# Block 1's gated delta rule: from four tiles of 128 tokens, solved and carried forward per direction, to eight chunks of 64 with both directions in step

## What was changed

The tile's two halves are now chunks of their own. The sixth level and the second product of the fifth (`pd`) are gone, u and w are taken by 64x64 products from the halves, and the recurrence has 8 steps that both directions take together. The key, query and decay products are made for 64x64 blocks, and the decay is handled for both directions in one go. The level masks are multiplied into the lower blocks by GpSimd, once a level and ahead of the product; y is copied from PSUM by ScalarE, where VectorE masked it before. GpSimd also takes the multiplication by beta. The attention's products stand behind the second product of a level instead of ahead of it, and the order of the mix products at the end is new.

```diff
-        RECUR = {(1, 5): [("so", 0, 0, 0)],
-                 (2, 2): [("so", 0, 1, 1), ("ws", 1, 0, 1)], (2, 3): [("so", 1, 0, 1), ("ws", 1, 1, 0)], (2, 4): [("so", 1, 1, 0)],
-                 (3, 1): [("ws", 2, 0, 2)], (3, 2): [("so", 2, 0, 2)],
-                 "end": [("open", 0, EARLY[:2]), ("ws", 2, 1, 3), ("ws", 3, 0, 3), ("open", 0, EARLY[2:]),
-                         ("so", 2, 1, 3), ("so", 3, 0, 3), ("open", 1, EARLY[:2]), ("ws", 3, 1, 2), ("open", 1, EARLY[2:]),
-                         ("so", 3, 1, 2), ("open", 2, EARLY), ("open", 3, EARLY[:3])]}
-        MIX_AT = {(3, 2): (0, EARLY[:4]), (3, 3): (1, EARLY[:4]), (3, 4): (0, EARLY[4:]), (3, 5): (1, EARLY[4:]), (3, 6): (2, EARLY)}
-        FIRST_VALUES = {(1, 4): (0, 0), (2, 1): (1, 1)}
+        RECUR = {(2, 1): [("so", 0)], (2, 2): [("ws", 1)], (2, 3): [("so", 1)], (2, 4): [("ws", 2)], (2, 5): [("so", 2)],
+                 (3, 1): [("ws", 3)], (3, 2): [("so", 3)],
+                 "end": [("mix", 2, EARLY[4:]), ("mix", 3, EARLY[4:]), ("ws", 4), ("mix", 0, EARLY[4:]), ("mix", 1, EARLY[4:]),
+                         ("so", 4), ("open", 2, EARLY[4:]), ("open", 3, EARLY[4:]), ("ws", 5), ("open", 0, EARLY[:3]),
+                         ("so", 5), ("open", 0, EARLY[3:]), ("ws", 6), ("open", 1, EARLY[:2]), ("so", 6), ("open", 1, EARLY[2:4]),
+                         ("ws", 7), ("open", 1, EARLY[4:]), ("so", 7)]}
+        MIX_AT = {(3, 2): ("mix", 2, EARLY[:4]), (3, 3): ("mix", 3, EARLY[:4]), (3, 4): ("mix", 0, EARLY[:4]), (3, 5): ("open", 2, EARLY[:4])}
+        MIX_BEHIND = {(3, 4): ("mix", 1, EARLY[:4]), (3, 5): ("open", 3, EARLY[:4])}
...
+            def decay_rows(t):
+                o = banks.new(("gb", t))
+                pe.wait_ge(*banks.free(("gb", t)))
+                for d in range(2):
+                    for h in range(H):
+                        for b in HALVES:
+                            last = mm(o[b, 256 * d + HD * h:256 * d + HD * h + HD], g_log[b, t, d, h:h + 1].to_broadcast([HD, HD]),
+                                      K("half_tri")[b, HD * d:HD * d + HD], start=True, stop=True)
+                last.then_inc(banks.when_full(("gb", t)), 1)
 
...
             def solve_left(t, lv):
                 o = banks.new(("y", t, lv))
                 pe.wait_ge(*banks.free(("y", t, lv)))
+                pe.wait_ge(masked_ready, LAST * t + lv)
                 if lv == 1:
-                    pe.wait_ge(g_then_turned, 1 + TURNS * t + 1)
+                    pe.wait_ge(inverse_turned, LAST * t + 1)
                 else:
                     pe.wait_ge(*banks.read_out(("p", t, lv - 1)))
-                low = lowers[t % 2]
-                if lv < LAST:
-                    for d in range(2):
-                        for h in range(H):
-                            for b in HALVES:
-                                last = mm(o[b, 256 * d + HD * h:256 * d + HD * h + HD], low[b, d, h, b], invT[t % 2][b, d, h, :], start=True, stop=True)
-                else:
+                low = masked(t, lv)
+                for d in range(2):
                     for h in range(H):
...
             def solve_right(t, lv):
                 o = banks.new(("p", t, lv))
                 pe.wait_ge(*banks.free(("p", t, lv)))
                 pe.wait_ge(*banks.read_out(("y", t, lv)))
-                if 1 < lv < LAST:
-                    pe.wait_ge(g_then_turned, 1 + TURNS * t + lv)
-                elif lv == LAST:
-                    pe.wait_ge(*banks.read_out(("pd", t, LAST - 1)))
-                if lv == LAST:
-                    for h in range(H):
-                        for d in range(2):
-                            b = HALVES[d]
-                            last = mm(o[b, HD * h:HD * h + HD], inv[t % 2][b, d, h, :], across[t % 2][b, h, :], start=True, stop=True)
-                    last.then_inc(banks.when_full(("p", t, lv)), 1)
-                    return
+                pe.wait_ge(inverse_turned, LAST * t + lv)
                 for d in range(2):
                     for h in range(H):
                         for b in HALVES:
                             last = mm(o[b, 256 * d + HD * h:256 * d + HD * h + HD], inv[t % 2][b, d, h, :], turned[t % 2][b, d, h, :], start=True, stop=True)
                 last.then_inc(banks.when_full(("p", t, lv)), 1)
-                if lv < LAST - 1:
-                    return
-                o = banks.new(("pd", t, lv))
-                pe.wait_ge(*banks.free(("pd", t, lv)))
+
+            def values_and_keys(t):
+                far = banks.new(("uwB", t))
+                pe.wait_ge(*banks.free(("uwB", t)))
+                pe.wait_ge(*banks.read_out(("p", t, LAST)))
                 for d in range(2):
+                    o = banks.new(("uwA", t, d))
+                    pe.wait_ge(*banks.free(("uwA", t, d)))
+                    pe.wait_ge(vk_ready, G(t, d) + 1)
+                    for h in range(H):
+                        for b in range(2):
+                            n0 = HD * (h // 2)
+                            to = o[hpart(h), 256 + n0:256 + n0 + HD] if b == h % 2 else far[hpart(h), 128 * d + n0:128 * d + n0 + HD]
+                            last_w = mm(to, vk[d][HALVES[b], 1, h, :], invT[t % 2][HALVES[b], d, h, :], start=True, stop=True)
+                    if d == 1:
+                        last_w.then_inc(banks.when_full(("uwB", t)), 1)
                     for h in range(H):
                         for b in HALVES:
-                            last = mm(o[b, 256 * d + HD * h:256 * d + HD * h + HD], turned[t % 2][b, d, h, :], inv[t % 2][b, d, h, :], start=True, stop=True)
-                last.then_inc(banks.when_full(("pd", t, lv)), 1)
-
...
-                pe.wait_ge(full_ready, t + 1)
-                for d in range(2):
-                    o = banks.new(("uw", t, d))
-                    pe.wait_ge(*banks.free(("uw", t, d)))
-                    pe.wait_ge(*banks.read_out(("p", t, LAST)))
-                    pe.wait_ge(vk_ready, G(t, d) + 1)
-                    for h in range(H):
-                        mm(o[:, HD * h:HD * h + HD], full[t % 2][:, d, h, :], vk[d][:, 0, h, :], start=True, stop=True)
-                    for h in range(H):
-                        last = mm(o[hpart(h), 256 + P * (h // 2):256 + P * (h // 2) + P], vk[d][:, 1, h, :], full[t % 2][:, d, h, :], start=True, stop=True)
-                    last.then_inc(banks.when_full(("uw", t, d)), 1)
+                values_and_keys(t)
+            pe.wait_ge(*banks.read_out(("mixT", 2)))
             for kind, *at in RECUR["end"]:
...
+            def copy_solved(t):
+                copy_out(("uwB", t), w_of(t)[:, :, 1], lambda o: o[:, 0:256].rearrange("p (d g n) -> p d g n", d=2, g=2))
+                for d in range(2):
+                    key = ("uwA", t, d)
+                    act.wait_ge(*banks.full(key))
+                    o = banks.tile(key)
+                    act.activation(w_of(t)[:, d, 0], o[:, 256:384].rearrange("p (g n) -> p g n", g=2), ACT.Copy).then_inc(act_step, 1)
+                    act.wait_ge(act_step, act_steps())
+                    for b in range(2):
+                        u = u_of(STEP_OF[(d, t, b)])[HALVES[b]]
+                        act.activation(u, o[HALVES[b], 0:256].rearrange("p (h n) -> p h n", h=H), ACT.Copy).then_inc(act_step, 1)
+                        act.wait_ge(act_step, act_steps())
+                    act.sem_inc(banks.when_read(key), 1)
 
...
             for t in range(4):
                 for lv in range(1, LAST + 1):
-                    if t < 3 and lv in (2, 4):
-                        decay_exps(t + 1, lv // 2 - 1)
+                    copy_out(("y", t, lv), turned[t % 2], lambda o: o.rearrange("p (d h n) -> p d h n", d=2, h=H))
                     attend(n)
...
+            def lower_rows(t):
                 for par in range(2):
                     dve.wait_ge(*banks.read_out(("kk", t, par)))
-                dve.wait_ge(decay_masked, G(t, d) + 1)
-                low = lowers[t % 2][:, d]
-                if t > 1:
-                    dve.wait_ge(*banks.full(("uw", t - 2, d)))
-                V.tensor_tensor(low, kk_sb, emat, ALU.mult).then_inc(dve_step, 1)
-                dve.wait_ge(dve_step, dve_steps())
-                V.tensor_tensor(low, low, beta[:, t, d, :].unsqueeze(2).to_broadcast([P, H, P]), ALU.mult).then_inc(dve_step, 1)
+                dve.wait_ge(decay_masked, t + 1)
+                V.tensor_tensor(lowers[t % 2], kk_sb.unsqueeze(1).to_broadcast([P, 2, H, HD]), emat, ALU.mult).then_inc(dve_step, 1)
                 dve.wait_ge(dve_step, dve_steps())
                 dve.sem_inc(lower_ready, 1)
 
...
+            def new_values(s):
+                for d in range(2):
+                    dve.wait_ge(*banks.read_out(("uwA", CHUNK_AT[s][d][0], d)))
+                two = lambda o, at: o[:, at:at + P].rearrange("p (g n) -> p g n", g=2)
+                for par in range(2):
+                    dve.wait_ge(*banks.full(("ws", s, par)))
```

(199 more changed lines are left out.)

449 lines of the change are left out of this document (200 added, 249 removed).

## The computation

```python
DN_CHUNK = 64
def chunk_gated_delta(q, k, v, g, beta, s0):
    ...
    gc = jnp.cumsum(chunks(g), axis=-1)
    decay = jnp.exp(jnp.where(incl, gc[..., :, None] - gc[..., None, :], -jnp.inf))
    kb = kc * bc[..., None]
    lower = jnp.where(strict, jnp.einsum('bnhid,bnhjd->bnhij', kb, kc) * decay, 0.0)
    t_inv = lax.linalg.triangular_solve(eye + lower, ..., left_side=True, lower=True, unit_diagonal=True)
    u = t_inv @ (vc * bc[..., None])
    w = t_inv @ (kb * jnp.exp(gc)[..., None])
    qk = jnp.where(incl, jnp.einsum('bnhid,bnhjd->bnhij', qc, kc) * decay, 0.0)
    q_dec = qc * jnp.exp(gc)[..., None]
    k_dec = kc * jnp.exp(gc[..., -1:] - gc)[..., None]
    g_last = jnp.exp(gc[..., -1])
    def step(s, xs):
        u_i, w_i, qk_i, qd_i, kd_i, gl_i = xs
        v_new = u_i - jnp.einsum('bhcd,bhde->bhce', w_i, s)
        o_i = jnp.einsum('bhcd,bhde->bhce', qd_i, s) + jnp.einsum('bhcj,bhje->bhce', qk_i, v_new)
        s = s * gl_i[..., None, None] + jnp.einsum('bhcd,bhce->bhde', kd_i, v_new)
        return s, o_i
```

## Baseline

| | before |
|---|---|
| time, median of 3 (lowest to highest) | 2093.53 us (2090.22 to 2097.61) |
| time of the profiled execution | 2093.12 us |
| its span, mean granted TensorE clock | 2091.3 us, 0.903 |
| TensorE busy in the whole span | 1683.9 us (81%) |
| VectorE / ScalarE / GpSimd busy | 625.5 / 278.3 / 106.0 us |
| chain that ended last, by engine | PE 50%, DMA 41%, DVE 5% |
| first wait of MoE 1 on its weights in that chain | at 405.77 us |

### Its profile

The page is one execution under the profiler, slowest core; times in us unless marked ns, Lnnn a source line. Parts: engine busy times, 40 slices in busy tenths (PEclk is TensorE's granted clock), DMA queues, the critical chain, the costliest instruction groups (busy, mean ns, idle before and its releaser), DMA issues.

```text
span 2091.3 us, 25943 instructions
## 1 busy us (share of the span) xinstructions
PE 1683.9 (81%) x10346; PEld 859.7 (41%) x10346; DVE 625.5 (30%) x1223; ACT 278.3 (13%) x584; POOL 106.0 (5%) x137
## 2 busy tenths in 40 slices
PE   7998889866666666556666566999999999999997
PEld 3676778411111111111111112888888533333332
DVE  3888665300000000000000001575613422222222
ACT  3213330200000000000000001212520100000001
POOL 0023321100000000000000001010200000000000
PEclk9999989987787778888877877999999999999999
DMA  9861014999999999999999999477347999999996
GB/s 399 353 249 78 3 50 168 380 433 426 435 431 431 431 431 431 431 431 427 432 435 431 431 431 399 161 303 285 107 161 298 396 427 427 427 427 427 429 428 292
DMA packets 55057, 730.47 MB, mean 349 GB/s; under 512 B 6145, under 2 KB 6593, under 8 KB 11330
## 3 DMA queue, kind: packets, MB, share of 16 engines
q1 hardware_dynamic: 52848, 722.23, 82.4%
q10 hardware_dynamic: 2130, 7.14, 1.0%
HBM read 728.26 MB, written 1.09 MB: 349 GB/s over the span
## 4 chain that ended last, share of the span: by engine, by line
PE 50%; DMA 41%; DVE 5%; issue 2%; ACT 1%; POOL 1%; DVEq 0%; SPq 0%; ACTq 0%; POOLq 0%
DMA ring<-in_w_moe 40%; PE psum L939 9%; PE psum L1145 8%; PE psum L614 5%; PE psum L980 5%; PE psum L960 2%; PE psum L632 2%; PE psum L1295 2%; PE psum L1307 1%; PE psum L1458 1%; PE psum L1321 1%; PE psum L1838 1%; PE psum L1758 1%; PE psum L914 1%; PE psum L1784 1%
## 5 line engine op out<-in xcount | busy, mean ns | idle before, releaser
L614 PE MATMUL psum<-ring,main 128*32 128x512 f32 x2016 | 331.3, 818 | 186.8 <-DMA ring<-in_w_moe 179.3
L614 PEld LDWEIGHTS psum<-ring,main 128*32 128x32 f32 x2016 | 76.0, 143 | 430.9 <-DMA ring<-in_w_moe 225.1
L632 PE MATMUL psum<-ring,main 128*32 128x512 f32 x1000 | 149.6, 745 | 79.3 <-DMA ring<-in_w_moe 78.6
L674 DVE TENSOR_TENSOR main<-main,psum 128x512 f32<-128x512 f32 x16 | 11.0, 688 | 559.9 <-ACT main L695 559.9
L1145 PE MATMUL psum<-main,ring 128*128 128x256 f32 x768 | 169.3, 382 | 0.0
L939 PE MATMUL psum<-ring,main 128*64 128x512 f32 x688 | 153.8, 594 | 4.7 <-DMA ring<-in_w_moe 4.5
L1145 PEld LDWEIGHTS psum<-main,ring 128*128 128x128 f32 x768 | 146.6, 192 | 20.4 <-issue 0.5
L632 PEld LDWEIGHTS psum<-ring,main 128*32 128x32 f32 x1000 | 33.0, 127 | 176.8 <-DMA ring<-in_w_moe 108.7
L939 PEld LDWEIGHTS psum<-ring,main 128*64 128x64 f32 x688 | 48.6, 137 | 104.9 <-issue 92.5
L677 DVE TENSOR_TENSOR main<-psum,main 128x512 f32<-128x512 f32 x16 | 11.1, 692 | 246.2 <-PE psum L632 246.2
L695 ACT ACTIVATE main<-psum 128x512 f32<-128x512 f32 x16 | 9.6, 597 | 511.6 <-PE psum L614 511.6
(11 more groups left out here) (510 smaller groups left out, 2020.4 us busy)
## 6 DMA issues: line engine op xcount, KB each, us to landing
ring<-in_w_moe SPq DMA_DIRECT2D x70, 4096.0 KB, 23.7
ring<-in_w_moe SPq DMA_DIRECT2D x105, 2048.0 KB, 22.7
main<-in_w_moe SPq DMA_DIRECT2D x20, 2048.0 KB, 29.4
ring<-in_w_in SPq DMA_DIRECT2D x34, 1024.0 KB, 6.6
main<-in_w_moe SPq DMA_DIRECT2D x33, 1024.0 KB, 19.8
ring<-in_w_mod_t SPq DMA_DIRECT2D x24, 1024.0 KB, 6.9
main<-in_w_mod_t SPq DMA_DIRECT2D x16, 1024.0 KB, 8.2
ring<-in_w_moe SPq DMA_DIRECT2D x13, 1024.0 KB, 12.6
```

Source lines behind the costliest of these rows:

```text
L614: last = mm(psum[32 * j:32 * j + 32, b, :], xg1[:, k, :], w[:, 512 * j:512 * j + 512], start=k == 0, stop=k == KT - 1)
L632: last = mm(psum[q:q + 32, BANK_Y, :], hidT[:, P * (f % 4) + 32 * (f // 4):P * (f % 4) + 32 * (f // 4) + 32], w[:, r, 512 * g:512 * g + 51 ...
```

## On the chip

Run time went down by 1.5%.

| | before | after |
|---|---|---|
| time, median (lowest to highest), 4 runs each on one chip | 2091.88 us (2089.89 to 2097.61) | 2061.36 us (2059.41 to 2064.06) |
| ratio, 95% interval | | 0.9851 (0.9827 to 0.9875) |
| span of the profiled execution, granted clock | 2091.3 us, 0.903 | 2058.6 us, 0.898 |

The change makes the kernel faster by 1.5%, 30.5 us between the medians and 32.7 us between the two spans. The traces place it by five marks, each read from the order of the instructions in time. The levels of the kernel before begin at 175.5 us, and its last products of u and w end at 345.1 us; the 178 and 342 us given for them ahead of the prediction were too narrow.

A forecast was written before the change was run, and what follows sets the result against it. TensorE in program order was taken to set the pace, with waits inside the levels. Saving 27 us of its work and 10 us of levels and gaps, against 3 to 5 us of tail, gave about 33 us less: 2060 us, between 2043 and 2080.

The forecast's parts named there:

- What bounds the stretch: TensorE in program order, with waits inside the levels: In the levels, TensorE sets the pace: busy 22.4 of 25 us; one level takes 10.8 us, 3.1 of them waiting.
- 27 us of TensorE work removed, counted in full: Sixth level 4.6 us, level five's second product 4.6, decay rows 4, u and w 8, key, query and recurrence products 6.
- Four levels fewer and smaller gaps, 10 us: In the levels, four levels with their waits go and gaps like that of 3.1 us shrink: 10 us saved.
- VectorE's own relief: In the levels, VectorE loses 24 masking copies of 0.69 us, 16 us, and some 3 us a tile of decay and lower rows.
- ScalarE copies y in the same time, so moving it changes little; GpSimd's masks fit beside the levels: In the levels, ScalarE's copy hardly shortens a level's chain; GpSimd's five masks a tile should fit beside them.
- A tail of more dependent steps, 3 to 5 us: Seven dependent state steps instead of three, the last four behind all levels, partly uncovered by mix products: 3 to 5 us lost.
- What the stage saves moves all that follows: MoE 1's weight loads start when this stage frees their slots, so whatever it saves should move everything after it.
- The strongest way to the other side: GpSimd's masks and ScalarE's queued copies stretch 20 levels by 2 us each, tail 10 us more: near 2105 us; slower: 0.04.

## Afterwards

### Why the prediction was right, and where its terms were off

The forecast was 2060 us, between 2043 and 2080, and faster; measured are 2061.36 us and 1.5% less. The total is better than its terms: TensorE's work was put 6 us too low, the waits 4 us too high and the tail 2 to 4 us too low, and these cancel. The mechanism held; that the middle of the range was met within 2 us is in part luck.

- **What bounds the stretch: TensorE in program order, with waits inside the levels.** Right, and both parts count. One product more in each of the 20 levels made TensorE busy for 15.8 us more and the levels 13.6 us longer; a bare sixth level in each tile, 12.0 us more busy and 5.1 us more idle, lengthened them by 17.1 us. The reading that led there had a slip: the two instants of 277.78 and 288.57 us belong to second products of levels, not first ones. The distance, one level of 10.8 us, is the same.
- **27 us of TensorE work removed, counted in full.** Counting it in full held nearly, the amount was too small. TensorE is busy for 33.0 us less in the levels (149.1 to 116.1 us): the sixth level's products 5.5 us where 4.6 were forecast, second products of the fifth level 4.5 (4.6), u and w 7.8 (8), the decay rows 3.6 (4), and keys, queries and recurrence 10.1 where 6 were forecast. The stretch shrank by more than the work, and of 15.8 us of busy time added by one more product a level 13.6 showed.
- **Four levels fewer and smaller gaps, 10 us.** Too large: TensorE's idle time in the levels fell by 5.9 us (20.5 to 14.6). The waits in front of the second products did shrink, from 11.5 to 1.5 us, and 3.9 us behind the sixth levels went with them. But 8.8 us of new waits arose behind VectorE's decay and query rows for the next tile, which the forecast did not have. Making VectorE's rows for the next tile twice, 6.3 us of them inside the levels, lengthened the levels by 4.4 us. VectorE's own relief was larger than forecast, 34.3 us less busy, where 16 us of copies and 3 us a tile make 28. (The 24 masking copies of 0.69 us are 20 of them and 4 copies of 0.43 us.)
- **ScalarE copies y in the same time, so moving it changes little; GpSimd's masks fit beside the levels.** Right. With masking back on VectorE the kernel took 2065.17 us (ratio 0.9864 for 0.9851), the levels 1.6 us more. The part of the change that moves work between engines is not what made it faster.
- **A tail of more dependent steps, 3 to 5 us.** Right in kind, too small: from the last u products to the router's weights 26.2 us instead of 19.0, 7.2 us lost, with TensorE busy for 18.7 us in both. The chain of waits of the kernel after shows why. Four steps stand there, each on the state of the one before, and the last two pass through nine and six small operations of the recurrence on VectorE, one behind the other. Here are the nine (start us, us, what):

```profile
319.70 0.30 DVE ring L2971
320.02 0.30 DVE ring L2971
320.46 0.44 DVE ring L2976
320.92 0.30 DVE main L2982
321.24 0.30 DVE main L2982
321.57 0.43 DVE ring L2986
322.24 0.50 DVE ring L2999 x2
...
322.86 0.43 DVE ring L3006
```

  No run undid this part, so the tail's price is read from the traces. The run with the four other pieces put back agrees: its levels begin 0.5 us earlier and are 0.7 us shorter than in the kernel before, its tail is 6.3 us longer (25.3 us), and it asks for the router's weights 5.0 us later (369.1 for 364.1). In its span it ends 7.9 us above, so 2.9 us more arise behind the tail.
- **What the stage saves moves all that follows.** Right: 32.9 us at the router's weights, 32.0 us at the same expert in MoE 1, 32.7 us at the end.
- **The strongest way to the other side**, levels stretched by GpSimd's masks and ScalarE's queue, did not happen: the levels became shorter, from 7.1 us each with all that lies between them (169.6 us for 24) to 6.5 us (130.7 for 20). Its own sum was off too: 2060 with 20 levels of 2 us and 10 us of tail is 2110, not 2105.

**The main cause.** The levels' stretch fell from 169.6 to 130.7 us because four levels with their hand-overs and 33 us of TensorE's work are gone. A sixth level per tile, one more product per level, VectorE's rows made twice and its masks put back, all at once, brought the stretch back to 168.8 us and the kernel to 2099.46 us. Of the 38.1 us that they cost together, the sixth levels (17.1) and the products (13.6) by themselves make 30.7, the rows 4.4 and the masks 1.6. The pieces put back resemble those taken away, they are not the same ones, and the attention's new place was not undone by itself.

### What to carry to other kernels

When an engine works in program order between waits, split a stretch into its busy and its idle time, and forecast each: here busy fell by 33.0 us and idle by 5.9. A line's own busy time is a poor price, since groups overlap: the added products had 24.5 us on their line, made the engine busy for 15.8 us more and the stretch 13.6 us longer. Price a dependent level by adding a bare one (here 4.3 us). When gaps close in one place, look for the ones that open behind the next engine's work: here 10.0 us of waits went in front of the second products and 8.8 us arose behind VectorE's rows. Cutting a step out of a chain was worth far more than moving its work to an idle engine: the same change did both, and the moving was worth 2 to 5 us of 39. Splitting one long recurrence into more, shorter steps is paid where nothing is left to fill it: count the small dependent operations of each step there.

### What the runs showed of the hardware

VectorE's operation on L2923, with two inputs from SBUF, takes 0.75 us, and 1.66 us while GpSimd reads SBUF beside it, in the timeline of the kernel after:

```profile
223.27 1.66 DVE L2923 SCALAR_TENSOR_TENSOR ring<-ring,main 128x512 f32<-128x512 f32 x1
...
224.56 6.01 POOL L3669 TENSOR_TENSOR ring<-ring,main 128x512 f32<-128x512 f32 x5 [0.18 <-POOL ring L3663]
...
226.95 0.69 DVE L3088 TENSOR_TENSOR main<-main,psum 128x512 f32<-128x512 f32 x1 [0.39 <-PE psum L1783]
...
229.44 1.67 DVE L2923 SCALAR_TENSOR_TENSOR ring<-ring,main 128x512 f32<-128x512 f32 x1
...
238.13 0.75 DVE L2923 SCALAR_TENSOR_TENSOR ring<-ring,main 128x512 f32<-128x512 f32 x1
```

L3088, which has one operand in PSUM, stays at 0.69 us in the midst of GpSimd's masks (L3669). Three of the eight uses are stretched, and each ends 0.55 us behind the end of the GpSimd instruction that ran when it began, or began 0.03 us later: the use at 223.27 us ends at 224.93, GpSimd's L3663 at 224.38; that at 229.44 ends at 231.11, a mask at 230.56; a third at 263.46 us takes 1.29 us and ends at 264.75, L3663 at 264.20. So such an instruction seems to wait for a whole GpSimd instruction, and its cost depends on when it starts. The Trainium skill, "SBUF — State Buffer", section "Who interferes with whom", says that a VectorE instruction with two SBUF inputs contends with a GpSimd instruction that reads SBUF, and that one with at most one SBUF input, outside the two-port modes, does not; the trace agrees. Over its eight uses L2923 has a mean of 1047 ns, where the same operation had 752 ns before, 2.4 us in all. It is not the masks alone: without them the mean was still 932 ns, beside GpSimd's operations that begin a tile's inverse (L3661 and L3663).
